# Shift and scale vectors of the conditioning summed along the row by VectorE in a two-layer encoder trunk

## The diff under test

The weights of the shift and scale jobs (0, 1, 3, 4, 6, 7, 9, 10) are laid out with outputs on the partitions. VectorE multiplies each half granule by `silu(c)`, which a new 512 KB load puts into every partition, and sums along the row in the same instruction; `store_columns` adds the bias with nothing from TensorE, ScalarE or GpSimd. Two of these granules, one of job 3 and one of job 4, are taken a split later. The gate jobs (2, 5, 8, 11) stay as they were. At the start ScalarE scales x in place of VectorE, granule 1 is loaded ahead of x, and the first two splits of VectorE stand elsewhere. GpSimd makes all mixing rows ahead of job 11, in eight places instead of four. In the diff `...` leaves lines out.

```diff
@@ -109,14 +109,17 @@
 
 SH1, SC1, G1, SH2, SC2, G2 = range(6)
 JOBS = [(layer, which) for layer in range(2) for which in (SH1, SC1, G1, SH2, SC2, G2)]
-RET_SUMS = {2: 2, 3: 3, 4: 4, 5: 5}
+RET_SUMS = {2: 2, 5: 5}
+GATE_JOBS = [j for j, (_, which) in enumerate(JOBS) if which in (G1, G2)]
+COLUMN_JOBS = [j for j, (_, which) in enumerate(JOBS) if which not in (G1, G2)]
 
 GATE_ROW = {(0, G1): 0, (0, G2): 1, (1, G1): 2, (1, G2): 0}
 FINAL_ROW = 1
...
@@ -200,7 +201,11 @@
         mix_ws = area[:, 6144:6656].rearrange("p (g n) -> p g n", g=GM_GROUPS)
         mix_bs = area[:, 6656:7168].rearrange("p (g n) -> p g n", g=GM_GROUPS)
         mix_rows = area[:, 7168:7680].rearrange("p (g n) -> p g n", g=GM_GROUPS)
-        mix_add = area[:, 7680:8192].rearrange("p (b n) -> p b n", b=2)
+        def mix_add(ch):
+
+            place = area[:, 7680:8192] if ch % 8 < 4 else const[:, 3 * P:3 * P + 2 * SEQ]
+            return place[:, (ch % 4) * P:(ch % 4 + 1) * P]
+
         def mixed(c):
 
             place = scratch if c < 4 else mixture
...
@@ -323,9 +329,11 @@
                 sp.dma_start(rows[:, GATE_ROW[key], :], gate_bias[i:i + 1, :].to_broadcast([P, D])).then_inc(row_s[i], 16)
 
             sp.dma_start(small[:, :], small_in).then_inc(small_s, 16)
+            sp.dma_start(c_row[:, :], c_in.to_broadcast([P, D])).then_inc(c_row_s, 16)
             load(0)
+            load(1)
             sp.dma_start(x[:, :, :], x_in.rearrange("(t p) n -> p t n", p=P)).then_inc(x_in_s, 16)
-            for n in range(1, N_OF[M_MOE[0]] + RING):
+            for n in range(2, N_OF[M_MOE[0]] + RING):
                 load(n)
...
@@ -365,18 +373,13 @@
 
         @block.tensor
         def _(pe):
-            def sum_mod(job, bank):
+            def sum_gate(job, bank):
 
                 pe.wait_ge(ada_dve, 4 * job + 4)
-                if job >= 2:
-                    pe.wait_ge(ada_pool, turns(job, 3))
-                if JOBS[job] in GATE_ROW:
-                    for h in range(2):
-                        last = pe.matmul(ps[:, bank + h, :], ones[:, :], acc_of(job)[:, h * 512:(h + 1) * 512], start=True, stop=True)
-                else:
-                    for k in range(KC):
-                        last = pe.matmul(ps[:, bank, k:k + 1], acc_of(job)[:, k * P:(k + 1) * P], ones[:, 0:1], start=True, stop=True)
-                last.then_inc(mod_summed, 1)
+                pe.wait_ge(ada_pool, turns(job, 3))
+                for h in range(2):
+                    last = pe.matmul(ps[:, bank + h, :], ones[:, :], ada_acc[:, h * 512:(h + 1) * 512], start=True, stop=True)
+                last.then_inc(gate_summed, 1)
...
@@ -441,17 +444,14 @@
             pe.wait_ge(set_up, 1)
             pe.wait_ge(const_s, 16)
             turn_xn(0)
-            sum_mod(0, 4)
-            sum_mod(1, 5)
 
 
             pe.wait_ge(h_act, 4)
             pe.wait_ge(h_dve, 4)
-            pe.wait_ge(mod_stored, 2)
             for i in range(6):
                 bank = 4 * (i % 2)
                 if i and i - 1 in RET_SUMS:
-                    pe.wait_ge(mod_stored, RET_SUMS[i - 1] + 1)
+                    pe.wait_ge(gate_stored, GATE_JOBS.index(RET_SUMS[i - 1]) + 1)
                 if i >= 2:
                     pe.wait_ge(group_act, i - 1)
                     pe.wait_ge(group_dve, i - 1)
@@ -467,7 +467,7 @@
                             pe.wait_ge(group_act, i)
                             pe.wait_ge(group_dve, i)
                         if i in RET_SUMS:
-                            sum_mod(RET_SUMS[i], 4 - bank)
+                            sum_gate(RET_SUMS[i], 4 - bank)
                         if i in (2, 3):
                             if i == 2:
                                 pe.wait_ge(rot_done, 2 * HEADS)
...
@@ -515,15 +515,10 @@
             begin()
             for kp in range(8):
                 m = M_RET_OUT + kp
-                if kp == 1:
-                    sum_mod(6, 6)
                 pe.wait_ge(piece_low_s, kp + 1)
                 dense_rows(m, *rows_of_piece(kp % 2), 0, kp == 7).then_inc(w_used, 1)
                 if kp + 2 < 8:
                     turn_gated(kp + 2)
-            pe.wait_ge(mod_stored, 7)
-            sum_mod(7, 6)
-
 
             def gather_products(ks, bank, n, done):
...
@@ -770,14 +765,11 @@
                 for kp in range(4):
                     m = M_GM + 12 + 8 * i + 4 + kp
                     if i == 0 and kp == 3:
-                        pe.wait_ge(mod_stored, 10)
+                        pe.wait_ge(mix_taken, 8)
                         mix(1)
-                    if kp == 2 and i < 2:
-                        pe.wait_ge(mix_taken, (8, 20)[i])
-                        sum_mod(9 + i, 4)
                     pe.wait_ge(piece_low_s, 8 + 4 * i + kp + 1)
                     dense_rows(m, *rows_of_piece(kp % 2), 0, (i, kp) == (2, 3)).then_inc(w_used, 1)
-            sum_mod(11, 4)
+            sum_gate(11, 4)
 
             experts(1)
 
...
@@ -823,20 +815,24 @@
             def step(m):
 
                 split_high(act, m)
-                if m in ADA_WITH:
+                if m in ADA_WITH and ADA_WITH[m][0] in GATE_JOBS:
                     scale_ada(*ADA_WITH[m])
 
+            act.wait_ge(c_row_s, 16)
+            act.activation(c_row[:, :], c_row[:, :], ACT.Silu).then_inc(c_row_ready, 1)
             act.wait_ge(small_s, 16)
             act.activation(c_act[:, :], small_of("c"), ACT.Silu).then_inc(c_ready, 1)
             act.wait_ge(c_ready, 1)
-            act.wait_ge(x_in_s, 16)
-            act.wait_ge(set_up, 1)
-            square_and_root(0)
-
             act.wait_ge(lg_ready, 1)
             act.activation(lg[:, 1, :], lg[:, 0, :], ACT.Exp, scale=-1.0).then_inc(act_chain, 1)
             act.wait_ge(lg_ready, 2)
             act.activation(lg[:, 3, :], lg[:, 2, :], ACT.Ln).then_inc(act_chain, 1)
+            act.wait_ge(x_in_s, 16)
+            act.wait_ge(set_up, 1)
+            square_and_root(0)
+            for t in range(TT):
+                act.wait_ge(rstd_ready, t + 1)
+                act.activation(xn[:, t, :], x[:, t, :], ACT.Copy, scale=rstd[:, t:t + 1]).then_inc(xn_ready, 1)
             step(0)
             h_of(0, h_ret, True)
             step(1)
@@ -865,9 +861,6 @@
                     else:
                         ins = act.activation(ret_g[:, t, at:at + 512], src, ACT.Silu)
                 ins.then_inc(group_act, 1)
-
-            for kp in range(4):
-                scale_ada(6, kp)
 
             act.activation(warm[:, 5:6], eps[:, :], ACT.Sqrt)
...
@@ -1072,9 +1064,9 @@
                 pool.wait_ge(mix_s, 32)
                 for ch in range(first, last):
                     g = ch * P // (GM_HALF // GM_GROUPS)
-                    if ch >= 4:
-                        pool.wait_ge(mix_taken, ch - 3)
-                    to = mix_add[:, (ch // 2) % 2, (ch % 2) * P:(ch % 2 + 1) * P]
+                    if ch >= 8:
+                        pool.wait_ge(mix_taken, ch - 7)
+                    to = mix_add(ch)
                     pool.tensor_scalar(to, mix_rows[:, g, :], ln_b[:, ch:ch + 1], None, ALU.mult).then_inc(mix_scaled, 1)
                     pool.wait_ge(mix_scaled, ch + 1)
                     pool.tensor_tensor(to, to, mix_bs[:, g, :], ALU.add).then_inc(mix_add_s, 1)
@@ -1093,7 +1085,7 @@
                 pool.wait_ge(dist_ready, h + 1)
 
 
-            ada_parts = [(job, kp) for job in range(2, 12) for kp in range(4)]
+            ada_parts = [(job, kp) for job in GATE_JOBS for kp in range(4)]
             for w in range(2):
                 while ADA_OF[ada_parts[0]] < N_OF[4 * (w + 1) + LEAD - 1]:
                     add_ada(*ada_parts.pop(0))
...
@@ -1117,10 +1109,9 @@
             for job, kp in ada_parts:
                 if (job, kp) == (8, 0):
                     add_outputs(0)
+                if (job, kp) == (11, 0):
+                    mix_rows_plus_bias(0, GM_HALF // P)
                 add_ada(job, kp)
-
-                for first, last in {(9, 1): [(0, 4)], (9, 2): [(4, 8)], (9, 3): [(8, 12)], (10, 0): [(12, 20)], (10, 3): [(20, 24)]}.get((job, kp), ()):
-                    mix_rows_plus_bias(first, last)
             add_outputs(1)
 
...
@@ -1138,51 +1129,61 @@
 
                 n = ADA_OF[job, kp]
                 wait_landed(dve, n)
-                acc = acc_of(job)
-                for part in range(2 if job < 2 else 1):
-                    rows_w = ring[:, n % RING, part, :]
-                    c = c_act[:, 2 * kp + part:2 * kp + part + 1]
-                    if kp == 0 and part == 0:
-                        if job >= 2:
-                            dve.wait_ge(mod_summed, job)
-                        ins = dve.tensor_scalar(acc, rows_w, c, None, ALU.mult)
+                if job in GATE_JOBS:
+                    rows_w = ring[:, n % RING, 0, :]
+                    c = c_act[:, 2 * kp:2 * kp + 1]
+                    if kp == 0:
+                        dve.wait_ge(gate_summed, GATE_JOBS.index(job))
```

(150 more changed lines are left out.)

1 line of the change is left out of this document (removed).

## The program it belongs to

```python
c_act = jax.nn.silu(c)                                   # (1, 1024)
for i in range(DEPTH):                                   # DEPTH = 2
    mod = c_act @ w_ada[i] + b_ada[i]                    # w_ada[i]: (1024, 6144)
    sh1, sc1, g1, sh2, sc2, g2 = [m[:, None, :] for m in jnp.split(mod, 6, axis=-1)]
    h = _rmsnorm(x, norm_g[i, 0]) * (1 + sc1) + sh1
    y = _retention_mixer(h, ...) if kind == 0 else _gmlp_mixer(h, ...)
    x = x + g1 * y
    h = _rmsnorm(x, norm_g[i, 1]) * (1 + sc2) + sh2
    x = x + g2 * _grouped_moe(h, router_w, router_b, moe_w_gate_up[i], moe_w_down[i])
return _rmsnorm(x, final_g)
```

## Baseline

| | before |
|---|---|
| median of 3 runs | 1132.23 us (1132.19 to 1132.72) |
| the profiled execution | 1132.12 us, span 1130.3 us |
| TensorE matmul busy | 1064.6 us (94%) |
| VectorE busy | 897.6 us (79%) |
| ScalarE busy | 683.4 us (60%) |
| GpSimd busy | 214.1 us (19%) |
| read from HBM | 332.51 MB, 298 GB/s over the span |

### One profiled run, no edit

The page is one execution under the profiler, slowest core; times in us unless marked ns, Lnnn a source line. Parts: engine busy times, 40 slices in busy tenths (PEclk is TensorE's granted clock), DMA queues, the critical chain, the costliest instruction groups (busy, mean ns, idle before and its releaser), DMA issues.

```text
span 1130.3 us, 13681 instructions
## 1 busy us (share of the span) xinstructions
PE 1064.6 (94%) x5318; PEld 891.1 (79%) x5318; DVE 897.6 (79%) x800; ACT 683.4 (60%) x569; POOL 214.1 (19%) x124
## 2 busy tenths in 40 slices
PE   2799999899999999999989999998989999999996
PEld 2798886586788888888868897988778888888885
DVE  6788675567889989899965687585889998899987
ACT  3643465454777777777745454345547776777774
POOL 0785443220000000001003377541000000000100
PEclk9999999899999999999999998999999999999999
DMA  9947888472699989999955656658339999899991
GB/s 384 381 191 311 304 316 334 181 306 104 229 386 348 391 328 364 378 364 384 406 175 205 270 226 240 247 196 320 150 121 365 351 389 368 326 385 364 374 399 70
DMA packets 48290, 337.14 MB, mean 298 GB/s; under 512 B 5466, under 2 KB 5722, under 8 KB 8544
## 3 DMA queue, kind: packets, MB, share of 16 engines
q1 hardware_dynamic: 46784, 331.48, 75.6%
q0 software_dynamic: 576, 1.60, 0.7%
q10 hardware_dynamic: 864, 3.15, 0.7%
HBM read 332.51 MB, written 4.19 MB: 298 GB/s over the span
## 4 chain that ended last, share of the span: by engine, by line
PE 75%; DVE 11%; ACT 4%; issue 4%; POOL 3%; DMA 2%; SPq 0%; DVEq 0%; ACTq 0%; POOLq 0%
PE ps L602 31%; PE ps L404 17%; PE ps L624 12%; PE ps L426 8%; ACT w_high L285 2%; DVE w_low L291 2%; DMA ring<-stream_dram 2%; PE ps L534 2%; POOL ada_acc L1067 2%; DVE ada_acc L1154 1%; PE ps L611 1%; PE ps L499 1%; PE ps L378 1%; POOL area L1078 1%; DVE area L1154 1%
## 5 line engine op out<-in xcount | busy, mean ns | idle before, releaser
L291 DVE TENSOR_TENSOR w_low<-ring,w_high 128x2048 fp32r<-128x2048 f32 x262 | 614.4, 2351 | 124.8 <-ACT w_high L285 122.6
L285 ACT CAST w_high<-ring 128x2048 fp32r<-128x2048 f32 x262 | 500.2, 1912 | 206.6 <-PE ps L404 59.1
L1067 POOL TENSOR_TENSOR ada_acc<-ada_acc,ring 128x1024 f32<-128x1024 f32 x40 | 113.2, 2829 | 279.5 <-DVE ada_acc L1154 147.2
L602 PE MATMUL ps<-w_high,h_high 128*128 128x512 f32 x512 | 160.9, 395 | 3.4 <-DVE h_low L1482 3.4
L602 PE MATMUL ps<-w_low,h_high 128*128 128x512 f32 x512 | 158.1, 390 | 0.0
L602 PE MATMUL ps<-w_high,h_low 128*128 128x512 f32 x512 | 157.9, 390 | 0.0
L1111 POOL DMA_INDIRECT x<-y_kept_dram,back_i x4 | 10.7, 2675 | 537.2 <-DMA y_kept_dram<-scratch 536.6
L602 PEld LDWEIGHTS ps<-w_high,h_low 128*128 128x128 f32 x512 | 96.1, 188 | 20.4
L602 PEld LDWEIGHTS ps<-w_low,h_high 128*128 128x128 f32 x512 | 96.1, 188 | 20.4
L602 PEld LDWEIGHTS ps<-w_high,h_high 128*128 128x128 f32 x512 | 93.4, 188 | 21.3 <-DVE h_low L1482 3.8
L426 PE MATMUL ps<-h_high,w_high 128*128 128x256 f32 x320 | 91.5, 286 | 3.7 <-ACT area L808 3.7
(11 more groups left out here) (206 smaller groups left out, 1424.1 us busy)
## 6 DMA issues: line engine op xcount, KB each, us to landing
ring<-stream_dram SPq DMA_DIRECT2D x310, 1024.0 KB, 7.0
y_kept_dram<-scratch ACTq DMA_DIRECT2D x6, 512.0 KB, 9.1
rows<-gate_bias_dram SPq DMA_DIRECT2D x4, 512.0 KB, 8.9
x<-x_dram SPq DMA_DIRECT2D x1, 1024.0 KB, 7.0
out_dram<-xn SPq DMA_DIRECT2D x2, 512.0 KB, 3.9
area<-decay_dist_dram SPq DMA_DIRECT2D x1, 512.0 KB, 13.5
rows<-final_g_dram SPq DMA_DIRECT2D x1, 512.0 KB, 4.5
const<-const_dram SPq DMA_DIRECT2D x1, 384.0 KB, 12.7
```

Source lines behind the costliest of these rows:

```text
L285: act.copy(w_high[:, m % SPLIT], ring[:, n % RING]).then_inc(high_ready, 1)
L291: dve.tensor_tensor(w_low[:, m % SPLIT], ring[:, n % RING], w_high[:, m % SPLIT].bitcast(F32), ALU.subtract).then_inc(low_ready, 1)
L602: last = pe.matmul(ps[:, 2 * (e % 2) + h, :], a[:, k, (g % 2) * P:(g % 2 + 1) * P], w[:, m % SPLIT, kc, h * 512:(h + 1) * 512], start=(k = ...
L1067: pool.tensor_tensor(acc, acc, ring[:, ADA_OF[job, kp] % RING, 1, :], ALU.add).then_inc(ada_pool, 1)
```

## Measured

Run time stayed within half a per cent, down by 0.31%.

| | before | after |
|---|---|---|
| median | 1132.19 us (1130.4 to 1133.25, 9 runs) | 1128.15 us (1125.79 to 1129.71, 9 runs) |
| ratio to before | 1 | 0.9969, 95% interval 0.9959 to 0.9979 |
| the profiled execution | 1132.12 us, span 1130.3 us | 1125.79 us, span 1123.9 us |
| TensorE matmul busy | 1064.6 us | 1046.8 us |
| VectorE busy | 897.6 us | 908.6 us |

The kernel is faster by 0.31% (1132.19 x 0.0031 = 3.5 us), where 10.5 us were forecast. TensorE's work shrank by 17.8 us and VectorE's grew by only 11.0 us, so the missing time is neither of these. The profiled execution is the fastest of its nine: it is 6.4 us shorter in span than the one of before, and still 4 us short of the forecast.

What follows compares the result with a forecast made beforehand. TensorE was taken to set the time through the dense projections. Sums -9, start -1.5, GpSimd's hold -2 and added VectorE passes +2 gave -10.5 us, so 1121.7 us, with a range of 1117 to 1127.5.

Steps and rivals of the forecast that it cites:

- The removed sums: Five of eight sums, between dense matmuls in retention and gMLP, leave the path at 1.7 to 1.9 us each: 8.5 to 9.5 us.
- The start: Before the first matmul, x's scaling goes to ScalarE and a 2.20 us split moves behind the stored scale: 1.5 us gained.
- GpSimd's hold on the mixing rows: In the gMLP stage GpSimd's additions no longer delay the mixing rows: some 2 of TensorE's 3.3 us idle come back.
- The added VectorE passes: Second passes for 24 granules, 16 beside dense work, add about 21 us; most hides, 2 us lost to waits on splits.

## Afterwards

### Why the prediction was wrong, and where its mechanism held

The forecast was 1121.7 us, 10.5 us below 1132.2; measured were 1128.15 us, 0.9969 of the kernel before (0.9959 to 0.9979).

**The main cause: the shorter program made a taken branch land at the end of a block of instructions.** Behind the experts of layer 0 TensorE jumps over code for an overflow that does not occur. It then transposes the tokens and runs some fillers (matmuls on constants, results unused) ahead of the gMLP stage. The change removed 198 instructions ahead of that jump. In the changed kernel TensorE then ran 5 of 16 transposes, stood still for 5.16 us, until 2.4 us after the load of the next 16 KB of instructions had begun, and went on at half clock (0.51 granted from 575 to 582 us, where the kernel before had full clock), so that the gMLP stage began 14.2 us after the last filler ahead of the jump instead of 7.9 us. Adding 16 instructions (four tiny matmuls) to the code that is jumped over took the time to 1120.25 us, 0.9897 of the kernel before; adding 196 took it to 1120.27 us, 0.9878. Adding 56 such instructions to the kernel before, which makes the same shift (198 fewer, modulo 256, to two instructions) with nothing else changed, made it slower, 1.0037 of itself (1.0023 to 1.0052), with a stop of 4.54 us after the sixth transpose. With 236 instructions added to the changed kernel, which puts the block's end 32 instructions behind the landing, the stop came after the fifteenth transpose and the time was 0.9954. The position of the code alone is thus worth 8 to 10 us by the ratios between the changed kernel and its two padded forms without a stop (16 and 196 instructions added; 7.9 us by the medians, 6.0 between the fastest executions). The traces show less of it at the branch: from the last filler to the gMLP stage these two take 8.7 and 10.1 us, 5.5 and 4.1 us less than the changed one. Where the rest goes stays open; the changed kernel's trace is of the fastest of its nine executions.

The Trainium skill, "Runtime: NRT & Kernel Launch", section "Instruction fetch mechanics", states blocks of 16 KiB (256 instructions) and that a taken branch outside the blocks on hand stalls until its block is there. The traces agree (in each of the eight a load of 16,384 bytes begins behind the branch and ahead of the first transpose), and put a second price beside it: in all eight traces the block after the landing one began to load only 5.6 to 6.3 us behind the first, so a landing near a block's end is paid for twice.

**The step that failed** is the list of what the change removes, adds or moves: it counted the removed matmuls by their time and left out that removing them moves all of TensorE's later code. There was no term for it, so the move was put at nothing; it cost 6.3 us at the branch in the changed kernel's trace. A hint stood in the trace of before: TensorE waited 2.9 us for "issue" ahead of the same transposes.

**The removed sums, put at 8.5 to 9.5 us: right in mechanism, and no less than that.** With the eight sums put back as unused work, the kernel took 1131.37 us, 0.9984 of the kernel before, against 0.9878 without them at a like code position: some 12 us by the ratios and 11 by the medians. In its trace four of the five sums between dense matmuls are on the chain of waits, at 1.68 to 1.95 us each, which is the size forecast; the 2 to 3 us beyond that were not separated.

**The start, put at 1.5 us: about right, though hardly any of it was left in the changed kernel's own trace.** TensorE's first dense matmul began 1.32 us earlier (37.19 against 38.51), but 0.14 us of it were left at 86 us. The three kernels that differ from it only in instructions never executed (16, 196 and 236 added) do the same work up to there, and in their traces the first dense matmul began 1.7 to 2.2 us earlier and 1.0 to 1.8 us were left at 86. What differs is how long the dense matmuls ran at the slow pace (one each 0.21 us): until 42.6 in the changed kernel, until 40.3 to 41.9 in the padded ones, and from 38.51 to 42.1 in the kernel before. TensorE had stood idle for 11.6 us ahead of them, with the two first sums gone. Windows of the changed kernel (length, busy us of PE, PEld, DVE, ACT, POOL, granted clock, DMA share, GB/s):

```profile
28.00:37.00 9.00, 0.00 (x0) 0.00 (x0) 8.74 (x17) 5.07 (x8) 0.00 (x0) 0.55 1.01 415
37.00:43.00 6.00, 5.81 (x29) 5.84 (x30) 5.05 (x5) 5.81 (x5) 5.45 (x2) 0.54 1.02 422
43.00:49.00 6.00, 6.00 (x53) 6.00 (x52) 1.28 (x1) 2.08 (x3) 5.82 (x4) 1.00 1.00 418
```

From 37 to 43 us at 0.54 of the clock 29 matmuls are done, from 43 to 49 at full clock 53. That the idle time is the reason was not shown. The padded kernels idle as long (11.6 to 11.7 us), and their clock rose sooner. With 24 matmuls on constants put into the idle time, which ended 5.5 us too early, the clock rose at 41.0 and the time was that of the kernel with 196 instructions added (0.9871 against 0.9878).

**GpSimd's hold on the mixing rows, put at 2 us: right.** Behind the first mixing stretch the time from the start of one matmul to the start of the next fell from 2.53 to 0.67 us. The forecast missed a second gain at that place: the kernel before ran 6.8 us of the gMLP stage at half clock (mean 0.94 from 640 to 700 us), the changed one none (1.00), worth some 3 us in these two traces.

**The added VectorE passes, put at 2 us lost: the wait was foreseen, its size varies.** A pass with its sum takes 1225 ns and 82 ns for the read, together no more than the 1316 ns of a pass before, and VectorE's 44.96 of 53 us from 80 to 133 left room. Two gaps of TensorE in the retention stage grew in the changed kernel's trace (start of one matmul to start of the next): from 1.47 to 2.05 us at 113, and from 1.90 to 2.44 us at 178, ahead of the sum of a gate vector. In the three padded kernels, which execute the same instructions there, the second gap was 3.01, 3.52 and 4.60 us. From 86 us to the products of probabilities and values, where two removed sums should give 3.4 us, the changed kernel gained 2.6 us on the kernel before; of the padded ones one gained 0.5, one lost 0.2 and one lost 2.4. So against those 3.4 us the four traces lost 0.8 to 5.8 us, where 2 us were forecast for the whole kernel. The chain ahead of the gap at 178 us goes over two ring loads in the changed kernel:

```profile
145.66 2.30 DVE ring L1148 x4
...
148.35 6.92 DMA ring<-stream_dram
...
163.19 8.35 DMA ring<-stream_dram
...
178.04 2.37 POOL ada_acc L1059
```

With 24 matmuls on constants added at the start, the same two loads took 9.00 and 9.57 us instead of 6.92 and 8.35, and TensorE's gap at this place was 6.03 us. This fits a wait that depends on how fast a load lands into a slot that VectorE's second pass frees later; that the pass is the reason was not tested.

Put together, the forecast's own terms add up to about what was measured once the code lies in a harmless place: the change is then worth 1.0 to 1.2% (0.9897 and 0.9878), 11.7 to 13.8 us, where 10.5 were forecast. Single terms were off on both sides: the sums and the clock of the gMLP stage gave more, the passes took more in some executions.

### What to carry to other kernels

An edit that changes the number of instructions of TensorE moves the landing of every later taken branch; where a timing moves in a stretch that the edit did not touch, look behind the branches for "issue" in the middle of a run of like instructions, and try a few idle instructions inside the branch that is jumped over before judging the edit. Compare two variants of a kernel only at like code positions, or the layout, here worth 0.4 to 0.9%, is read as the merit of the change. One trace is one execution: the changed kernel's own trace had 0.14 us of the start's gain left at 86 us, three more traces of the same instructions 1.0 to 1.8 us, so look at a second trace before explaining a small loss.

### What the runs showed of the hardware that was not expected

- Behind a taken branch the first block of TensorE's instructions and the second one began to load 5.6 to 6.3 us apart in all eight traces, with 16 KB each, whether TensorE ran out of instructions in between or not.
- Sixteen instructions that are never executed changed the whole kernel by 0.72%: 0.9969 to 0.9897 of the kernel before.
- VectorE's product with a sum along the row, 128 x 1024 in float32, takes 1225 ns and a read of the accumulator of 82 ns behind it, against 1316 ns for multiply and add without a sum.
